# A ring of sixteen expert weight slabs in place of twelve, in a two-block transformer kernel

**Trace summary.** The page is one execution under the profiler, slowest core; times in us unless marked ns, Lnnn a source line. Parts: engine busy times, 40 slices in busy tenths (PEclk is TensorE's granted clock), DMA queues, the critical chain, the costliest instruction groups (busy, mean ns, idle before and its releaser), DMA issues.

```text
span 2111.9 us, 23315 instructions
## 1 busy us (share of the span) xinstructions
PE 1956.1 (93%) x9049; PEld 1144.9 (54%) x9049; DVE 845.5 (40%) x1273; ACT 592.5 (28%) x917; POOL 36.7 (2%) x40
## 2 busy tenths in 40 slices
PE   7888889999999999999999988999999999999898
PEld 5656633322222222222222266888888778778786
DVE  6765431111111111111111165456456576876443
ACT  5553321110011000110010044443233343356651
POOL 1004000000000000000000000000000000000000
PEclk9988999999999999999999988999999999999999
DMA  8421579999999999999999952545345222221101
GB/s 256 140 90 35 202 292 422 422 422 422 422 422 422 422 422 422 422 422 422 422 422 422 422 183 100 198 132 186 130 160 181 80 80 81 90 70 40 41 21 40
DMA packets 132179, 528.11 MB, mean 250 GB/s; under 512 B 10006, under 2 KB 55892, under 8 KB 82836
## 3 DMA queue, kind: packets, MB, share of 16 engines
q1 hardware_dynamic: 129492, 520.56, 62.4%
q0 software_dynamic: 1008, 3.52, 0.7%
q10 hardware_dynamic: 1616, 3.15, 0.4%
HBM read 524.97 MB, written 2.23 MB: 250 GB/s over the span
## 4 chain that ended last, share of the span: by engine, by line
PE 53%; DMA 34%; DVE 6%; ACT 3%; issue 2%; SPq 1%; ACTq 0%; DVEq 0%
DMA w_expert<-in_w_up 17%; DMA w_expert<-in_w_gate 16%; PE bank L1085 6%; PE bank L868 5%; PE bank L869 5%; PE bank L870 5%; PE bank L889 5%; PE bank L891 5%; PE bank L890 5%; PE bank L908 1%; PE bank L1095 1%; DVE full L1761 1%; DMA raw<-in_w_ple_gate 1%; DVE w_lo L1698 1%; SPq L714 1%
## 5 line engine op out<-in xcount | busy, mean ns | idle before, releaser
L1085 PE MATMUL bank<-w_expert,chosen 128*64 128x512 f32 x2048 | 483.9, 602 | 63.1 <-DMA w_expert<-in_w_up 46.8
L1085 PEld LDWEIGHTS bank<-w_expert,chosen 128*64 128x64 f32 x2048 | 130.2, 136 | 396.8 <-issue 232.2
L1941 DVE TENSOR_TENSOR x_res<-x_res,bank 128x512 f32<-128x512 f32 x136 | 87.3, 683 | 428.6 <-PE bank L1104 408.2
L1095 PE MATMUL bank<-w_expert,hidden_t 128*64 128x512 f32 x1024 | 229.9, 596 | 5.9 <-ACT hidden_t L1510 4.6
L1698 DVE TENSOR_TENSOR w_lo<-raw,w_hi 128x2048 fp32r<-128x2048 f32 x75 | 173.1, 2308 | 149.2 <-ACT w_hi L1350 149.2
L1350 ACT CAST w_hi<-raw 128x2048 fp32r<-128x2048 f32 x75 | 142.9, 1905 | 158.3 <-PE bank L891 140.9
L868 PE MATMUL bank<-act_hi,w_hi 128*128 128x512 f32 x424 | 173.1, 408 | 0.1
L1963 DVE TENSOR_TENSOR hidden_rows<-gate_silu,bank 128x512 f32<-128x512 f32 x32 | 20.6, 683 | 365.2 <-PE bank L1085 365.2
L870 PE MATMUL bank<-act_hi,w_lo 128*128 128x512 f32 x424 | 166.0, 391 | 0.0
L869 PE MATMUL bank<-act_lo,w_hi 128*128 128x512 f32 x424 | 166.0, 391 | 0.0
L1095 PEld LDWEIGHTS bank<-w_expert,hidden_t 128*64 128x64 f32 x1024 | 74.6, 137 | 138.7 <-issue 121.1
(11 more groups left out here) (284 smaller groups left out, 2518.5 us busy)
## 6 DMA issues: line engine op xcount, KB each, us to landing
w_expert<-in_w_gate SPq DMA_DIRECT2D x128, 1024.0 KB, 24.9
w_expert<-in_w_up SPq DMA_DIRECT2D x128, 1024.0 KB, 26.8
w_expert<-in_w_down SPq DMA_DIRECT2D x128, 1024.0 KB, 26.6
raw<-in_a_w_in SPq DMA_DIRECT2D x24, 1024.0 KB, 6.1
raw<-in_b_w_in SPq DMA_DIRECT2D x16, 1024.0 KB, 5.3
raw<-in_a_ada_w SPq DMA_DIRECT2D x12, 1024.0 KB, 5.2
raw<-in_b_ada_w SPq DMA_DIRECT2D x12, 1024.0 KB, 6.9
raw<-in_kv_ada_w SPq DMA_DIRECT2D x8, 1024.0 KB, 5.6
```

Source lines behind the costliest of these rows:

```text
L1085: last = mm(PS[b0 + n][HALF[x], :], XE[:, k % 4, HALF[k // 4]], WE[place][:, r], start=(k == 0), stop=(k == KD - 1), skip_group_check=True)
L1095: last = mm(PS[4][HALF[x], :], HT[:, 2 * q + k, HALF[half]], WE[place][:, r], start=(i == 0 and k == 0), stop=(i == 7 and k == 1), skip_gr ...
L1941: tt(part, part, ps[:, :], ALU.add).then_inc(d_add, 1)
```

**Old kernel.**

| what | value |
|---|---|
| time, median of 3 runs | 2109.13 us (2108.97 to 2114.0) |
| time of the profiled execution | 2113.66 us |
| span of the profiled execution | 2111.9 us |
| mean granted TensorE clock | 0.978 of full |
| TensorE busy (matmul) | 1956.1 us, 93% |
| VectorE busy | 845.5 us, 40% |
| ScalarE busy | 592.5 us, 28% |
| moved by DMA | 528.11 MB, mean 250 GB/s |
| chain that ended last, by engine | TensorE 53%, DMA 34%, VectorE 6%, ScalarE 3% |

**Task.**

```python
D_MODEL, SEQ, N_EXPERTS, EC_CAPACITY, D_EXPERT = 1024, 512, 16, 2, 2048

def expert_choice_ffn(h, w_router, w_gate, w_up, w_down):
    B, S, D = h.shape
    cap = EC_CAPACITY * S // N_EXPERTS                    # 64
    aff = jax.nn.softmax(jnp.einsum('bsd,de->bse', h, w_router).astype(jnp.float32), axis=-1)
    gates, idx = lax.top_k(aff.transpose(0, 2, 1), cap)
    bidx = jnp.arange(B)[:, None, None]
    xe = h[bidx, idx]
    a = jnp.einsum('becd,edf->becf', xe, w_gate)
    b = jnp.einsum('becd,edf->becf', xe, w_up)
    ye = jnp.einsum('becf,efd->becd', jax.nn.silu(a) * b, w_down)
    return jnp.zeros_like(h).at[bidx, idx].add(ye * gates[..., None].astype(h.dtype))

def first_block(x, p, ...):
    ...
    x = x + jnp.concatenate([y_pool, y_attn], axis=-1) @ w_out[i]
    x = x + expert_choice_ffn(rms_norm(x, norm_ffn[i]), w_router[i], w_gate[i], w_up[i], w_down[i])
    g = jax.nn.sigmoid(rms_norm(x, norm_ple[i]) @ w_ple_gate[i])
    e = rms_norm(p[i] @ w_ple_proj[i], norm_ple_post[i])
    x = x + g * e
    ...
```

**Change tried.** The ring grows from twelve to sixteen places. Small tiles and the top-k scratch rows move to make room; the hidden rows are written over the silu of the gate; the second gain row gets a tile of its own. In the diff three of the sixteen places consist of two halves of 4 KB per partition that lie apart: (108, 197), (152, 188) and (128, 140). All places are now written and read as two rows of 1024 values. The first slab is loaded after the first attention's last output tile, three more after the pooling product; the last of the ring goes into the place of the top-k scratch. As 48 slabs are three rounds of sixteen places, SyncE's and TensorE's loops run over pairs of experts.

```diff
-RING_E = 12
+RING_E = 16
...
-        E_PLACES = (24, 32, 40, 56, 72, 112, 120, 16, 48, 64, 172, 180)
-        WE = [at(f"w_expert{i}", kb, [P, SLAB]) for i, kb in enumerate(E_PLACES)]
+        E_PLACES = ((108, 197), 172, 180, (152, 188), 24, 32, 40, 56, 72, 112, 120, (128, 140), 16, 48, 64, 144)
+
+        def expert_place(i, kb):
+            first, second = kb if isinstance(kb, tuple) else (kb, kb + 4)
+            gap = (second - first) * 256
+            whole = at(f"w_expert{i}", first, [P, gap + D]).ap()
+            return bass.AP(whole.tensor, whole.offset, [list(whole.ap[0]), [gap, 2], [1, D]])
+
+        WE = [expert_place(i, kb) for i, kb in enumerate(E_PLACES)]
...
-            sp.wait_ge(filled, fill_no(("pool", 3)))
+            sp.wait_ge(filled, fill_no(("ot1", 3)))
             sp.dma_start(PTOK[:, :, :], a["p"][0, 0].rearrange("(t p) d -> p t d", p=P)).then_inc(s_p, 16)
-            sp.dma_start(GROW[:, :], bc(a["norm_ffn"], 0, D)).then_inc(s_grow, 16)
             sp.dma_start(CL[:, :], c_late).then_inc(s_late, 16)
             sp.dma_start(QGS, c_steep).then_inc(s_late, 16)
-            sp.wait_ge(s_wz, 1)
-            sp.dma_start(WR[:, :, 0:NE], a["w_router"][0].rearrange("(k p) e -> p k e", p=P)).then_inc(s_wr, 16)
-            load(N_E - 1)
...
-                sp.dma_start(WE[place][:, :].rearrange("p (k n) -> p k n", k=1 if i < 16 else 2), src
-                             ).then_inc(e_loaded[place], 16)
+                if i < 16:
+                    src = src.rearrange("p k (x n) -> p (k x) n", x=2)
+                sp.dma_start(WE[place], src).then_inc(e_loaded[place], 16)
 
             for g in range(RING_E):
-                if g < 3:
-                    _, kind, i = stream[N_E - 4 + g]
+                if g == 1:
+                    load(N_E - 1)
+                    sp.wait_ge(filled, fill_no(("pool", 3)))
+                    sp.dma_start(GROW[:, :], bc(a["norm_ffn"], 0, D)).then_inc(s_grow, 16)
+                    sp.wait_ge(s_wz, 1)
+                    sp.dma_start(WR[:, :, 0:NE], a["w_router"][0].rearrange("(k p) e -> p k e", p=P)).then_inc(s_wr, 16)
+                if 4 <= g < 7:
+                    _, kind, i = stream[N_E - 8 + g]
                     sp.wait_ge(lo_ready, i + 1) if kind == "W" else sp.wait_ge(ada_fold, fold_done(i))
-                if g == 3:
+                if g == 7:
                     sp.wait_ge(filled, fill_no(("wout", 1, 3)))
-                if g == 7:
+                if g == 12:
                     sp.wait_ge(lo_ready, W_PROJ + 1)
-                if g == 8:
+                if g == 13:
                     sp.wait_ge(filled, fill_no(("proj", 1, 3)))
-                if g == 11:
-                    sp.wait_ge(k_step, 5 + 16 + 3)
+                if g == 15:
+                    sp.wait_ge(filled, fill_no(("pos_t",)))
                 load_expert(0, g, g)
-            with sp.Fori(0, NE - 1) as e:
-                for q in range(SLABS_E):
-                    sp.wait_ge(e_used, e * SLABS_E + (q + 1))
+            with sp.Fori(0, NE // 2 - 1) as e:
+                for q in range(2 * SLABS_E):
+                    sp.wait_ge(e_used, e * (2 * SLABS_E) + (q + 1))
                     r = q + RING_E
                     if r % SLABS_E in (0, 8, 16):
                         sp.sem_inc(place_free, 1)
-                    load_expert(e + r // SLABS_E, r % SLABS_E, r % RING_E)
-            for g in range(RING_E + (NE - 1) * SLABS_E, NE * SLABS_E):
+                    load_expert(e * 2 + r // SLABS_E, r % SLABS_E, r % RING_E)
+            for g in range(RING_E + (NE - 2) * SLABS_E, NE * SLABS_E):
                 sp.wait_ge(e_used, g - RING_E + 1)
                 load_expert(g // SLABS_E, g % SLABS_E, g % RING_E)
-            sp.wait_ge(n_xn, 8)
-            sp.dma_start(GROW[:, :], bc(a["norm_ple_post"], 0, D)).then_inc(s_grow, 16)
+            sp.wait_ge(e_used, e_last((152, 188)))
+            sp.dma_start(GROW_E[:, :], bc(a["norm_ple_post"], 0, D)).then_inc(s_grow, 16)
...
-            with pe.Fori(0, NE) as e:
-                for n in range(SLABS_E):
-                    place = n % RING_E
+            with pe.Fori(0, NE // 2) as pair:
+                for m in range(2 * SLABS_E):
+                    n, place, e, e_add = m % SLABS_E, m % RING_E, pair * 2, m // SLABS_E
                     if n == 0:
-                        pe.wait_ge(v_xe, e + 1)
-                    pe.wait_ge(e_loaded[place], e * (16 * SLABS_E // RING_E) + 16 * (n // RING_E + 1))
+                        pe.wait_ge(v_xe, e + (e_add + 1))
+                    pe.wait_ge(e_loaded[place], pair * (16 * 2 * SLABS_E // RING_E) + 16 * (m // RING_E + 1))
...
```

More of the change, by code:

```diff
@@ L140, in bass_kernel @@
         GSIL = at("gate_silu", 104, [P, D])
-        HR = at("hidden_rows", 108, [P, D])
+        HR = at("hidden_rows", 104, [P, D])
         Y = at("expert_out", 132, [P, 512])
[L143 to L146, removed]
-        E_ = at("ple_e", 156, [P, NT, D])
[L148 to L153, removed]
+        SELG = at("sel_gated", 134, [P, NT, P])
+        SELT = at("sel_gated_t", 136, [P, S])
+        SEL = at("sel", 138, [P, NT, CAP])
+        GROW = at("gain_row", 156, [P, D])
+        GROW_E = at("gain_row_ple", 152, [P, D])
+        E_ = at("ple_e", 156, [P, NT, D])
+        PH = at("p_hi", 96, [P, 2, S], F32R)
+        PL = at("p_lo", 100, [P, 2, S], F32R)
+        PTOK = at("p_tok", 104, [P, NT, 256])
+        WORK = [at(f"topk_work{i}", 144 + 2 * i, [NE, S]) for i in range(2)]
+        MASK = at("topk_mask", 148, [NE, S])
+        RANK = at("topk_rank", 150, [NE, S])
         WR = at("w_router_sb", 194.5, [P, KD, P // 4])
@@ L1083, in expert_in @@
                     for x in range(2):
-                        r = slice(x * D + n * 512, x * D + (n + 1) * 512)
-                        last = mm(PS[b0 + n][HALF[x], :], XE[:, k % 4, HALF[k // 4]], WE[place][:, r],
+                        last = mm(PS[b0 + n][HALF[x], :], XE[:, k % 4, HALF[k // 4]], WE[place][:, x, n * 512:(n + 1) * 512],
                                   start=(k == 0), stop=(k == KD - 1), skip_group_check=True)
@@ L1093, in expert_out @@
                     for x in range(2):
-                        r = slice(k * D + x * 512, k * D + (x + 1) * 512)
-                        last = mm(PS[4][HALF[x], :], HT[:, 2 * q + k, HALF[half]], WE[place][:, r],
+                        last = mm(PS[4][HALF[x], :], HT[:, 2 * q + k, HALF[half]], WE[place][:, k, x * 512:(x + 1) * 512],
                                   start=(i == 0 and k == 0), stop=(i == 7 and k == 1), skip_group_check=True)
@@ L1124, in _ @@
                         if n in (16, 20):
-                            pe.wait_ge(v_ht, e * 2 + (1 + (n == 20)))
+                            pe.wait_ge(v_ht, pair * 4 + (2 * e_add + 1 + (n == 20)))
                         expert_out(place, n - 16)
                     if n == 0:
-                        pe.wait_ge(v_y, e + 1)
-                        pe.wait_ge(v_st, e + 1)
+                        pe.wait_ge(v_y, e + (e_add + 1))
+                        pe.wait_ge(v_st, e + (e_add + 1))
                     if 1 <= n <= 4:
-                        combine(n - 1, e * 8)
+                        combine(n - 1, pair * 16 + 8 * e_add)
                     if n == 9:
-                        pe.wait_ge(d_add, e * 8 + 8)
-                        pe.wait_ge(d_selg, e + 2)
+                        pe.wait_ge(d_add, pair * 16 + 8 * (e_add + 1))
+                        pe.wait_ge(d_selg, e + (e_add + 2))
                         turn_selection()
                     if n == 15:
-                        pe.wait_ge(d_sel, e + 2)
+                        pe.wait_ge(d_sel, e + (e_add + 2))
                         gather()
                         for half in range(2):
-                            pe.wait_ge(d_hid, e * 2 + (half + 1))
+                            pe.wait_ge(d_hid, pair * 4 + (2 * e_add + half + 1))
                             turn_hidden(half)
                     if n == 18:
-                        pe.wait_ge(v_xg, e + 2)
+                        pe.wait_ge(v_xg, e + (e_add + 2))
                         turn_chosen()
@@ L1331, in _ @@
                 tm_unit(W_BO[h], [("bo", h, t) for t in range(NT)], BH, BL, from_lo(66) if h == 0 else None)
-        JUNK = at("junk", 148, [P, D])
+        JUNK = at("junk", 104, [P, D])
         @block.scalar
@@ L1978, in _ @@
             for t in range(NT):
-                stt(out=E_[:, t, :], in0=E_[:, t, :], scalar=ERSTD[:, t:t + 1], in1=GROW[:, :],
+                stt(out=E_[:, t, :], in0=E_[:, t, :], scalar=ERSTD[:, t:t + 1], in1=GROW_E[:, :],
                     op0=ALU.mult, op1=ALU.mult).then_inc(k_step, 1)
```

**Predicted.** The prediction took the weight stream to bound the kernel from about 305 to 1218 us. Its sum was 2109.1 - 9.9 (four more slabs landed before the loop) + 1.7 (4 KB halves) = 2100.9 us, range 2097 to 2108 us.

**Effect.** New time over old: 0.9969, so close to no change.

Over 20 runs of each kernel on the same chips the kernel after takes 2105.51 us in the median (2100.31 to 2110.52), the kernel before 2113.32 us (2107.61 to 2115.39). The ratio is 0.9969, with a 95% interval of 0.9961 to 0.9977: faster by 6.5 us, between 4.9 and 8.2 us (the two medians alone differ by 7.8 us, which lies inside). In per cent that is 0.31, between 0.23 and 0.39. The three runs that the prediction started from had a median of 2109.13 us, at the low side of what the longer series shows; so the ratio is the better measure of the change.

What follows compares the result with a forecast made beforehand.

Steps and rivals of the forecast that it cites:

- What bounds the stage: From about 305 to 1218 us the weight stream, flat at 422 GB/s, bounds the kernel; TensorE idles 46.8 us behind w_up.
- The gain of the ring: Before the loop: 16 slabs landed instead of 12, so the stream ends 4 x 2.49 = 9.9 us earlier.
- The loop's start: At 284.67 us, set by the top-k chain; first 10 us unchanged, TensorE's idle time behind weights falls about 10 us.
- The cost of the halves: In the expert stream: some 69 slabs in 4 KB pieces, at most 0.05 us each, 3.5 us; half taken, 1.7 us.
- Every slab split: Slower side, expert stream: 368 slabs in 4 KB pieces cost 18 us, time 2117 us; 0.07 for slower by over 0.3%.
- What stands behind the experts: After the experts' stage: the remaining work moves up unchanged, with no term of its own in the sum.
- faster by over 0.3%: Whole kernel: the outcome given chance 0.61, against 0.32 for within 0.3% and 0.07 for slower by over 0.3%.

**Why the prediction was right, and which term of it was mis-sized.**

**What bounds the stage: right.** The prediction said that the 384 expert slabs of 1.049 MB stream at a flat rate from shortly after the loop's begin to its end, and that TensorE waits for them. With the change TensorE's gate and up products still stood idle 44.4 us behind w_up alone (46.8 us before), and the chain of waits still went through a w_up load at the stage's end (22.53 us from 1171.07 us on).

**The gain of the ring: right, and it is the main cause of the faster kernel.** The prediction priced four more slabs landed ahead of the loop at 4 x 2.49 = 9.9 us. By the fifth expert the kernel after was 9.65 us ahead, counted from the first expert in each trace. With all sixteen places whole it was 9.2 us ahead, and still so at the sixteenth expert (872.97 against 882.14 us). With only twelve whole places, filled as early and with the same layout and loops, the gain was gone (ratio to the kernel before 0.9998). With the sixteen places of the change, but none of them filled before 241 us, it stayed (ratio 0.9974). So the number of slabs landed is what counts, and the early start only has to be early enough.

**The loop's start: nearly as forecast.** The prediction said that the loop begins when the top-k chain is done, that its first 10 us stay as they are, and that TensorE's idle time behind weights falls by about 10 us. The chain of waits of the kernel before does run through the top-k rows, the gathered rows and the chosen rows up to the first expert product at 284.67 us. In the first 10 us from that product on the DMA moved 2.3 slabs before and 2.1 after. The idle time of the gate and up products fell by 4.0 us with the change (63.1 to 59.1 us) and by 6.2 us with all places whole (56.9 us); another 2.3 us show as shorter busy time in both (483.9 to 481.6 us).

**The cost of the halves: the term that was mis-sized.** The prediction took half of "at most about 0.05 us a slab, 3.5 us in all", 1.7 us for 69 split slabs. Measured is 0.074 us a slab, from two doses: with 4.5 split slabs an expert (three places in halves) the experts were 59.98 us apart instead of 59.65 us, with 16.5 (eleven places in halves) 60.86 us. For 69 slabs that is 5.1 us. 3.8 us of it can be seen between the fifth and the sixteenth expert. With all places made whole the stream went back from 419 or 420 to 422 GB/s.

The step that failed was the reading of the price from a lone slab. One slab of 8 KB rows and one of 4 KB rows, each alone in a stretch of 5 us, both gave a DMA share of 0.63. The prediction put the difference between them at no more than the rounding could hide, 0.05 us, and took half of that without a further reason. But it was not the rounding that hid the price. The same two slabs in stretches of 4 us (length, busy us of five engines, granted clock, DMA share, GB/s), first 8 KB rows, then 4 KB rows:

```profile
226.00:230.00 4.00, 4.00 (x19) 3.33 (x18) 0.00 (x0) 0.00 (x0) 0.00 (x0) 1.00 0.79 262
1246.00:1250.00 4.00, 4.00 (x20) 3.30 (x19) 4.00 (x4) 0.00 (x0) 0.00 (x0) 1.00 0.78 262
```

Alone, the slab of 4 KB rows takes no more DMA time than the other. In the records of the packets an 8 KB packet takes 394 ns alone and 314 ns in the full stream, a 4 KB packet 195 ns alone and, in the kernel after, 163 ns in the full stream. So two halves cost 12 ns more than a whole in the full stream (0.10 us for the eight pairs of an engine, against 0.074 us by the pace of the experts), and nothing more alone, where every packet is slower. The trace of before had a better row, where the queue was full: behind the expert stream the slabs of w_ple_gate come in rows of 2 KB. Here they are, beside a stretch of 8 KB rows:

```profile
1216.00:1222.00 6.00, 5.16 (x24) 1.69 (x22) 0.17 (x1) 0.58 (x1) 0.00 (x0) 1.00 1.04 386
600.00:700.00 100.00, 92.78 (x412) 29.27 (x410) 17.02 (x42) 9.89 (x15) 0.00 (x0) 1.00 1.01 422
```

At 386 GB/s a slab takes 1.0486 / 0.386 = 2.72 us, at 422 GB/s 2.485 us: 0.23 us for 24 more packets on each of the 16 DMA engines (32 instead of 8), or 9.7 ns a packet. A split slab has 8 more packets on each engine, so this row gives 0.078 us for it; measured were 0.074 us. The sum would have been 2109.1 - 9.9 + 5.4 = 2104.6 us.

The Trainium skill, "DMA: Bandwidth & Descriptors", section "Why small descriptors are slow (HBM only)", gives each packet a fixed overhead of about three cycles; with the 850 MHz that the same page uses for the fabric, that makes 8 x 3.5 = 28 ns a split slab, as an estimate. The measured 74 ns decide: the direction agrees, the size does not. The same page (section "iDMA fabric — 4 AXI ports for 8 engines, asymmetric across TPBs") has a stream of 1 MiB loads in 4 KiB rows at 408.7 GB/s. No run here splits every slab; as an estimate from the runs, such a stream works out at 1.0486 / (2.485 + 0.074) = 410 GB/s, which agrees.

**"Every slab split" did not happen.** The way to the slower side was that the two-row form of all loads might turn each into 4 KB packets. The packet count grew by 9219, which is 72 slabs, so only the split places were. With all sixteen places whole, and all loads still written as two rows, the count was 132183, that of before.

**What stands behind the experts "moves up unchanged": not quite, by about 2 us.** The two profiled executions differ by 6.5 us: the kernel after is 1.39 us later at the first expert, wins 5.88 us in the loop, and wins another 2.0 us behind it. The 1.39 us are there before the change acts (the last w_out slab is issued at 163.52 us before and 164.94 us after). Besides small shifts, the 2.0 us come in three steps: 1.3 us won at about 1305 us of the trace of before, 1.1 us lost again at about 1880 us, 1.4 us won at about 2030 us. Each lies where the granted clock of TensorE was low in one trace and not in the other. Behind the last hidden rows it was at 1.2 GHz for 41.5 us in all before and for 37.0 us after. The first step lies in the stretches below: before, the clock was 0.72 of full (so part of the stretch at 1.2 GHz), and at the same place in the kernel after it was 1.00, all at 2.4 GHz. In both, TensorE had been busy for only about half of the 5 us ahead of it (2.72 us before, 2.46 us after). The stretch of before, then that of after:

```profile
1303.00:1308.00 5.00, 5.00 (x18) 3.94 (x17) 4.86 (x10) 3.57 (x5) 0.00 (x0) 0.72 0.48 186
```

```profile
1298.00:1303.00 5.00, 5.00 (x23) 3.83 (x22) 4.83 (x11) 3.69 (x5) 0.00 (x0) 1.00 0.55 198
```

From the last hidden rows to the end the kernel before took 911.7 us, and the five kernels with the change or a variant of it 909.4 to 910.1 us, the one with twelve places among them (909.9 us). So it does not need the larger ring. That is one profile of each, and whether it belongs to the rest of the change stays open.

**What does not add up in the loop.** 9.9 us of ring less 5.1 us of halves would be 4.8 us, and 5.9 us were seen. The landing records show one more difference. Each slab raises its semaphore sixteen times, and TensorE waits for the last. In the middle of the stream the first and the last of the sixteen come 3.45 us apart in the median before and 2.28 us apart with the change. By the bytes moved up to a landing, its slabs are complete about 1.2 us sooner, and 4.8 + 1.2 = 6.0 us. Where the first slab was held back the two come 3.49 us apart, 1.2 us more than with the change, and that kernel was 1.3 us slower in the loop. With all places whole they come 3.89 us apart, 1.6 us more, and of the 5.1 us for the halves only 3.3 us came back. This accounts for the sizes but was not tried by a run, and some tenths remain: with twelve whole places they come 3.21 us apart, and that kernel was 0.7 us slower in the loop than the kernel before. What sets the spread stays open; two kernels with the same split places differ in it.

**The number: in part luck.** The forecast was 2100.9 us and the median 2105.5 us. Two terms were too low: the time that it started from, by 4.2 us (2109.1 us against 2113.3 us), and the halves, by 3.4 us (1.7 us against 5.1 us). Two that it did not have went the other way: about 2.0 us behind the experts and 1.2 us from the landings. With the better start and the measured price of the halves the sum is 2113.3 - 9.9 + 5.1 = 2108.5 us, above the range of 2097 to 2108 us. That the time fell inside the range is owed in part to these two. And "faster by over 0.3%" holds by a hair: 0.31%, with an interval from 0.23% to 0.39%.

**What to carry to other kernels.**

Where a stream of weights is the limit from a loop's first step to its last, a larger ring is worth the transfer time of the additional slabs that have landed before the loop, once (here 9.2 of 9.9 us, with all places whole), and nothing in every round; filling the same places earlier is worth nothing if they were full in time. Anything that makes the transfers themselves slower is paid in every slab: here three of sixteen places in halves gave back about a third to a half of the gain (3.3 us in the loop against the kernel with whole places, 5.1 us by the price of a slab), and moving a few small tiles so that all places were whole kept it. Read the price of a shorter row from a stretch in which the queue is full, not from one transfer alone. And measure a gain of this size inside the trace, from one event of the loop to another: the first expert product of these six kernels began anywhere from 281.4 to 286.1 us.

**What the runs showed of the hardware that was not expected.**

- A DMA packet has a price even at 4 and 8 KB: about 9 ns a packet on each DMA engine (0.074 us / 8). A transfer alone in the queue does not show it (DMA time 0.79 of 4 us with 8 KB rows, 0.78 with 4 KB rows). The stream ran at 422 GB/s with all slabs in 8 KB packets, 419 to 420 with 3 of 16 places in 4 KB packets, 413 with 11 of 16, and at 386 GB/s in 2 KB packets.
- More places did not put more slabs in flight. From issue to landing of a slab in the middle of the stream it took 26.5 us in the median before, 27.0 us with sixteen whole places and 26.5 us with twelve, which is 10.7 to 10.9 slabs of 2.485 us each time. With more packets to a slab it was less: 24.3 us with the change and 20.3 us with eleven split places. Meanwhile the issuing instruction itself took 1.6 to 2.2 us in the median instead of the 0.33 to 0.37 us it takes on an idle queue. With sixteen whole places and with eleven split ones (duration ns, least, median and most, then first and last start):

```profile
L719 SPq DMA_DIRECT2D w_expert<-in_w_up x104: 429/2005/6047, 428.6 to 1161.3; - x104
...
DMA to landing us min/median/max: 23.1/27.0/29.6
```

```profile
L719 SPq DMA_DIRECT2D w_expert<-in_w_up x101: 542/2232/4201, 438.4 to 1178.1; - x101
...
DMA to landing us min/median/max: 18.7/20.3/22.0
```

  So the queue seems to take only so much at a time, and the ring beyond that holds slabs that have landed or places that wait to be issued. That cost nothing here, since the DMA was busy throughout.
- The sixteen parts of one slab do not land together: in the full stream the first and the last come 2.3 to 3.9 us apart in the median, depending on the kernel, and a slab can be used only when the last is there.
